# Three passes over the blocks of a dense tile: every block high by high first, then high weights by low data, then low weights by high data

## What was changed

A tile that is called whole or by halves (no single block, weights stationary, data scaled, nothing placed inside) goes to a new function, which runs over all blocks three times. The first pass waits for the unit's high weights and the block's high data, the second for low data, the third for low weights. Tiles that are called block by block stay as they were. The slot of a unit that ends within a tile is handed back in the third pass.

```diff
-            seen = {"low": 0, "weights": 0, "folded": 0, "spectrum": 0}
+            seen = {"low": 0, "weights": 0, "high": 0, "high weights": 0, "folded": 0, "spectrum": 0}
+
+            def whole_tile(T, t, dst, src, cols, conv_made, half, norm):
+
+                n, o = len(T["blocks"]), dst[:, cols]
+                for product in ("high", "low data", "low weights"):
+                    for i, (u, col, k) in enumerate(T["blocks"]):
+                        s, made = u % RING, conv_made + k + 1
+                        w = (w_lo if product == "low weights" else w_hi)[:, s, col:col + P]
+                        x = src[:, 1 if product == "low data" else 0, k, cols]
+                        if product == "high":
+                            if u + 1 > max(seen["weights"], seen["high weights"]):
+                                pe.wait_ge(sem("w_high"), u + 1)
+                                seen["high weights"] = u + 1
+                            if made > max(seen["low"], seen["high"]):
+                                pe.wait_ge(sem("high_done"), made)
+                                seen["high"] = made
+                        elif product == "low data" and made > seen["low"]:
+                            pe.wait_ge(sem("low_done"), made)
+                            seen["low"] = made
+                        elif product == "low weights" and u + 1 > seen["weights"]:
+                            low_made(pe, u)
+                            seen["weights"] = u + 1
+                        mm = nc.tensor.matmul(o, w, x, start=(product == "high" and i == 0),
+                                              stop=(product == "low weights" and i == n - 1))
+                        if product != "low weights":
+                            continue
+                        if last_block[u] == (t, i) and i < n - 1 and half != 0:
+                            mm.then_inc(sem("unit_used"), 1)
+                if half != 0:
+                    mm.then_inc(sem("tile_done"), 1)
+                elif norm:
+                    mm.then_inc(sem("half_done"), 1)
...
                 dst = banks[bank_of(t)]
+                if only is None and not T["rows"] and scaled and not inside:
+                    whole_tile(T, t, dst, src, cols, first_conv + late, half, norm)
+                    return
```

## The computation

```python
proj = h @ w_in                                   # 512 x 1024 by 1024 x D_IN
h = h + jnp.square(relu(rmsnorm(h, g) @ ffn_w1)) @ ffn_w2
merged = sigmoid(a_f) * y_f + sigmoid(a_r) * y_r
x = x + g1 * (merged @ w_out)
x = x + g2 * ((gelu(a) * b) @ w_down)
```

## Baseline

| what | value |
|---|---|
| median of 3 runs | 2901.09 us (2900.4 to 2901.26) |
| the profiled execution: its own time, its span | 2901.53 us, 2899.4 us |
| mean granted TensorE clock | 0.999 |
| busy: TensorE matmul, weight load | 2880.2 us (99%), 2411.7 us (83%) |
| busy: VectorE, ScalarE, GpSimd | 1570.5 us, 1109.2 us, 1590.3 us |
| chain of work that ended last | TensorE 97%, no other engine over 1% |

### Its profile

How to read it: one execution, slowest core, us unless ns; L and a number is a source line. 1 busy time by engine, 2 the same in 40 slices (tenths; PEclk the granted TensorE clock), 3 DMA queues, 4 the chain that set the end, 5 groups by cost and what they waited for, 6 DMA issues and landing times.

```text
span 2899.4 us, 49417 instructions
## 1 busy us (share of the span) xinstructions
PE 2880.2 (99%) x19658; PEld 2411.7 (83%) x19658; DVE 1570.5 (54%) x2227; ACT 1109.2 (38%) x1689; POOL 1590.3 (55%) x1912
## 2 busy tenths in 40 slices
PE   9999999999999999999999999999999999999998
PEld 7877777788888888888888898888898888988887
DVE  5467888424556676775434265445763441473635
ACT  4454445333543332443433243233443342342323
POOL 6432233355646676677444557565584444565654
PEclk9999999999999999999999999999999999999999
DMA  5311111332426777534222223232333222233232
GB/s 173 95 46 42 43 55 51 101 139 95 131 81 220 245 276 259 173 118 129 80 94 72 95 88 109 87 109 87 107 128 111 79 89 85 88 102 95 95 102 73
DMA packets 92292, 322.21 MB, mean 111 GB/s; under 512 B 10144, under 2 KB 14368, under 8 KB 91808
## 3 DMA queue, kind: packets, MB, share of 16 engines
q1 hardware_dynamic: 84544, 302.39, 31.9%
q10 hardware_dynamic: 7520, 16.67, 1.7%
HBM read 315.09 MB, written 3.93 MB: 110 GB/s over the span
## 4 chain that ended last, share of the span: by engine, by line
PE 97%; issue 1%; POOL 1%; DVE 1%; DMA 0%; ACT 0%; POOLq 0%; SPq 0%; ACTq 0%; DVEq 0%
PE bank L913 25%; PE bank L917 25%; PE bank L914 25%; PE bank L1261 2%; PE bank L906 2%; PE bank L908 2%; PE bank L907 2%; PE bank L1272 2%; PE bank L1280 1%; PE bank L941 1%; PE bank L943 1%; PE bank L942 1%; PE bank L965 1%; PE bank L967 1%; POOL w_lo L844 1%
## 5 line engine op out<-in xcount | busy, mean ns | idle before, releaser
L844 POOL TENSOR_TENSOR w_lo<-w_raw,w_hi 128x256 fp32r<-128x256 f32 x1736 | 1423.4, 853 | 980.0 <-ACT w_hi L1870 973.7
L913 PE MATMUL bank<-act,w_hi 128*128 128x512 f32 (+1 forms) x3464 | 1311.4, 379 | 4.9 <-POOL w_lo L844 2.4
L917 PE MATMUL bank<-act,w_lo 128*128 128x512 f32 (+1 forms) x3464 | 1291.5, 373 | 0.0
L914 PE MATMUL bank<-act,w_hi 128*128 128x512 f32 (+1 forms) x3464 | 1290.0, 372 | 0.6 <-issue 0.6
L913 PEld LDWEIGHTS bank<-act,w_hi 128*128 128x128 f32 x3464 | 651.8, 188 | 127.7 <-issue 8.9
L917 PEld LDWEIGHTS bank<-act,w_lo 128*128 128x128 f32 x3464 | 651.5, 188 | 116.2 <-issue 0.8
L914 PEld LDWEIGHTS bank<-act,w_hi 128*128 128x128 f32 x3464 | 652.4, 188 | 106.9
L1870 ACT CAST w_hi<-w_raw 128x1024 fp32r<-128x1024 f32 (+1 forms) x438 | 454.1, 1043 | 342.5 <-DMA w_raw<-in_weights 161.1
L1878 ACT ACTIVATE arena<-bank 128x512 f32<-128x512 f32 (+1 forms) x177 | 103.9, 590 | 416.9 <-PE bank L917 400.3
L862 POOL TENSOR_TENSOR stats<-stats,exponent 128x8 f32<-128x8 f32 (+2 forms) x38 | 46.5, 1224 | 296.4 <-DVE stats L2925 150.8
L2611 DVE TENSOR_TENSOR act<-tmp,act 128x512 fp32r<-128x512 f32 (+1 forms) x140 | 120.2, 858 | 77.4 <-ACT act L1897 72.9
(11 more groups left out here) (362 smaller groups left out, 3061.2 us busy)
## 6 DMA issues: line engine op xcount, KB each, us to landing
w_raw<-in_weights SPq DMA_DIRECT2D x471, 512.0 KB, 3.5
arena<-in_ada SPq DMA_DIRECT2D x96, 512.0 KB, 4.8
arena<-in_strips ACTq DMA_DIRECT2D x8, 448.0 KB, 3.7
arena<-in_x ACTq DMA_DIRECT2D x1, 2048.0 KB, 10.9
y_scratch<-tmp ACTq DMA_DIRECT2D x7, 256.0 KB, 2.0
arena<-y_scratch ACTq DMA_DIRECT2D x1, 1792.0 KB, 7.9
arena<-in_dft ACTq DMA_DIRECT2D x2, 777.5 KB, 4.3
arena<-in_x SPq DMA_DIRECT2D x3, 512.0 KB, 7.4
```

The costliest lines, as they stand in the source:

```text
L844: ins = nc.gpsimd.tensor_tensor(w_lo[:, k, cols], weights_of(u)[:, cols], w_hi[:, k, cols].bitcast(F32), ALU.subtract)
L913: nc.tensor.matmul(o, wh, xh, start=first, stop=False)
L914: nc.tensor.matmul(o, wh, xl, start=False, stop=False)
L917: mm = nc.tensor.matmul(o, wl, xh, start=False, stop=last)
```

## On the chip

About level: a run takes 0.16% more time than it did.

The changed kernel takes 2905.48 us (2904.62 to 2906.19, 22 runs) against 2900.97 us (2900.2 to 2901.67, 22 runs): a ratio of 1.0016, with a 95% interval from 1.0009 to 1.0022. It is slower by 4.5 us, or 0.16%. The two ranges do not touch, and the time lies 0.5 us above the predicted range.

What follows compares the result with a forecast made beforehand. The prediction took TensorE to bound the kernel wherever the change acts. With no matmul added or removed, an unmoved pace and at most about 1 us to gain, likely nothing, it forecast no measurable change: 2901.0 us, range 2897 to 2905 us.

Steps and rivals of the forecast that it cites:

- no time can be won at the waits: Heads of whole tiles: TensorE waited only 2.4 us for low weights and 0.9 us for low data in the entire span.
- The last of the waits for low weights that it counted: Of 2.4 us, 1.8 us in the first 50 us, the rest at 2050 us, where tiles opened block by block keep the old order.
- the pace does not move: Matmuls on TensorE: one every 0.227 us, with the same or other weights, also across a tile's head; met waits cost nothing.
- The way to the slow side that the prediction named: Some 300 whole tiles: two or so extra waits each, about 20 ns apiece, add 12 us, giving 2913 us; slower by over 0.2%: 0.10.
- the later return of the slots in six-block tiles: Six-block tiles only: a weight slot is handed back about two microseconds later, with five slots in the ring.
- so at most about 1 us can be gained, and likely nothing: Whole tiles: asking for low weights sixteen matmuls (3.6 us) later pays only where TensorE waited at the head, at most about 1 us.

## Looking back

### Why the prediction was wrong

The changed kernel took 2905.48 us against 2900.97, forecast were 2901.0. It is slower because in four of some 300 tiles TensorE stood still for data that the three passes ask for 3.2 us earlier than the old order.

**That no time can be won at the waits was right.** The prediction said that whole tiles nearly never stood waiting for low weights or low data, so a later request for them gains at most 1 us. (The last of the waits for low weights that it counted stands at 2060 us, not 2050; nothing hangs on it.) With four tiles, named below, put back to the old order and all others in three passes, the kernel took 2901.08 us, against 2900.96 us for the kernel before: the later requests gain nothing.

**That the pace does not move was right.** The three passes issue a matmul every 0.227 us like the old order, and the same run shows that some 300 whole tiles with their added waits cost 0.1 us together. The way to the slow side that the prediction named, 20 ns for each added wait and 2913 us, did not happen; the 20 ns were a supposition, and no run shows them. Nor did the later return of the slots in six-block tiles cost anything that can be measured.

**The step that failed is "so at most about 1 us can be gained, and likely nothing", taken as the whole effect of moving the waits.** It looked at what the new order asks for later and put at nothing what it asks for earlier. Block by block, the eighth block's data are read by the 22nd matmul of a tile; in three passes the eighth matmul needs their high part, 14 x 0.227 = 3.2 us earlier. For most tiles the data have long been there. But the first tile of the retention output and the first tile of the output projection, in each of two layers, begin while VectorE and ScalarE still make their last blocks. In the kernel before, the output projection's tile started at 1651.13 us, its last cast ended at 1653.62 us, and the read came at 1655.89 us. These 2.27 us to spare are less than the 3.2 us that the new order takes away, so about 0.9 us had to be lost there; 0.95 us was measured up to that matmul. At the three other heads the data had 1.91, 2.45 and 2.45 us to spare, and 1.30, 0.77 and 0.77 us were lost against the kernel before. All these rows were in the trace before, at places where TensorE showed no wait at all. That the time still stayed within 0.2% of the kernel before, to which the prediction gave a chance of 0.81, is luck: only four tiles had so little to spare, and the prediction had not looked.

**The main cause of the 4.5 us is these four tiles.** With only these four in three passes and everything else in the old order the kernel took 2905.06 us, 4.1 us more than before; with only the two retention-output tiles put back it took 2903.41 us, so both kinds lose, about 2.1 us for the retention tiles and 2.45 for the output projection's. With the first pass made to wait for the low data, which come 0.8 us after the high data, each of the four lost 0.8 us more, which shows that the arrival of the last block sets the loss. That kernel took 2910.66 us; of the 5.2 us that it took longer than the changed kernel, 3.2 lie at the four heads and 2.0 at three other tiles.

**Why the last block comes late.** It is made from what TensorE itself computed just before. The chain of work at the output projection's head in the changed kernel (start us, us, what) runs from TensorE through VectorE and ScalarE back to TensorE:

```profile
1647.99 3.19 PE bank L895 x14
...
1651.30 0.70 DVE arena L3246
...
1652.02 0.70 DVE arena L3251
...
1652.87 0.63 ACT act L1932
...
1653.54 2.56 PE bank L895 x10
```

VectorE can take up the eighth block only when the tile ahead has ended (L3246 reads its bank), and ScalarE casts it last. From this head to the end of that cast it is 2.49 or 2.50 us in the kernel before, in the changed one and in all four others, however early or late TensorE arrives. At the retention heads, where VectorE waits for four short matmuls just ahead of the tile, it is 2.42 us in all six. So no lead that TensorE has won earlier shortens the stall.

**Why nothing fills the hole.** At 1653.54 us the matmul that waited was the eighth of 24. The low data of the first seven blocks had been there since VectorE ended their last at 1651.14 us, and their high weights were in use, so by these rows seven matmuls could have run (no run tries that order); they stood behind it in TensorE's order. VectorE's subtraction that makes the low part in that place, timeline of the kernel after:

```profile
1650.45 0.69 DVE L2646 TENSOR_TENSOR act<-arena,act 128x512 fp32r<-128x512 f32 x1 [0.76 <-ACT act L1932]
...
1653.59 0.69 DVE L2646 TENSOR_TENSOR act<-arena,act 128x512 fp32r<-128x512 f32 x1 [0.76 <-ACT act L1932]
```

The first row is the seventh block, the second the eighth.

The Trainium skill says on its page "TensorE: Matmul & The Clock Gate", section "Step-by-step: what each phase is for", that only weight loads are pulled ahead while the matmuls stay in program order. The trace agrees as to the matmuls: none of the seven started in the hole. Here not even the waiting block's weights were loaded ahead. Their load begins with the matmul (TensorE's weight loads, timeline of the changed kernel), and the next matmul follows after 0.335 us:

```profile
1653.54 0.76 PEld L895 LDWEIGHTS bank<-act,w_hi 128*128 128x128 f32 x4 [1.21 <-ACT act L1932]
```

**Why the loss stays to the end.** TensorE is busy for all or nearly all of every stretch behind the four tiles, so nothing later takes the time back: set beside the run with the four tiles put back, matmul by matmul, the changed kernel leads by 0.3 us ahead of the first of the four heads, lags by 4.1 us behind the last and by 4.1 us at its end.

### What to carry to other kernels

A reordering moves every request both ways: list what each operand is asked for earlier as well as later, and compare the shift with the time that the operand had to spare, which the timeline shows even where no wait is listed. Here 2.3 us to spare against a shift of 3.2 us told the stall to a tenth of a microsecond. Splitting a sum into passes did no harm to tiles whose operands were all there; the first tile behind a producer did better here when it walked its blocks in the order in which they arrive.

### What the runs showed of the hardware

The listed idle time understates a stall of overlapping matmuls. The four waits are listed with 2.4 us of idle matmul time, while the four tiles took 4.3 us longer by the starts of the matmuls and the measured time grew by 4.5 us. Three things are missing from the list. Two gaps of 0.1 us, ahead of the seventh matmul at the retention heads, are too short to be listed as waits. A matmul is listed with 0.39 us (0.50 us right behind a hole) but follows the one before after 0.227 us, so 0.16 to 0.28 us of each hole is covered by the listed end. And behind each stall the matmuls come slower for about six steps, 0.12 to 0.14 us together.

TensorE's busy time even rose, from 2880.2 to 2881.5 us, while the kernel became slower. The Trainium skill says on its page "Perfetto Trace Analysis", section "Identifying the Most-Contended Engine", that the busy share of matmuls is not a good measure of how close a kernel is to its roofline, since matmuls are pipelined; the trace agrees that it is a poor measure, with those numbers.
